# Modulation products in two and four pieces, beside the history units and the attention scores

### Which function is being tuned?

```python
c_act = jax.nn.silu(c)
mod = c_act @ w_ada[layer] + b_ada[layer]          # w_ada: 2048 x 12288
shift1, scale1, gate1, shift2, scale2, gate2 = [m[:, None, :] for m in jnp.split(mod, 6, axis=-1)]
h = _layernorm(x) * (1.0 + scale1) + shift1
mix = _token_mixer(h, w_in[layer], ...)            # attention group and recurrent group
x = _layernorm(ALPHA * x + gate1 * mix, ln1_g[layer], ln1_b[layer])
h = _layernorm(x) * (1.0 + scale2) + shift2
x = _layernorm(ALPHA * x + gate2 * _swiglu(h, w_ffn_in[layer], w_ffn_out[layer]), ...)
```

### What does the change do?

In the attention stage each A unit is cut into four pieces of one column group (16 matmuls) each. A piece is issued on TensorE just ahead of a score product: pieces 0 and 1 in the step ahead of the unit's own step, pieces 2 and 3 in its own step. The unit's step in the table `ADA_ATTN` moves one later. In the history stage and for block 11 the unit is cut into two halves of 32 matmuls: the first half goes after the unit ("I", gr, 4), where the whole unit stood after ("I", gr, 7), and the second after ("I", gr, 6). The results go to columns 256 to 259 of their own PSUM banks (4 and 7), where before they took turns in the banks of the projections. VectorE adds the bias ahead of the second subtraction of the step.

```diff
-ADA_ATTN = {(0, 1): 12, (0, 4): 13, (0, 7): 14, (1, 2): 15, (1, 5): 16, (2, 0): 17, (2, 3): 18, (3, 4): 19}
+ADA_ATTN = {(0, 2): 12, (0, 5): 13, (1, 0): 14, (1, 3): 15, (1, 6): 16, (2, 1): 17, (2, 4): 18, (3, 5): 19}
...
+    for nb in range(8, 24):
+        bank["A", nb] = 7 if nb < 12 else (4 if nb < 20 else 5)
+        before["A", nb] = ("A", nb - 1) if nb not in (8, 12, 20) else None
...
-                for j in range(4):
+                for j in range(lo // 4, hi // 4):
                     for kc in range(16):
-                        mm = pe.matmul(bank[:, j:j + 1], place[:, kc, j * 128:(j + 1) * 128], c_act[:, kc:kc + 1], start=kc == 0, stop=kc == 15)
-                pe_unit.inc(mm, *name)
+                        mm = pe.matmul(bank[:, 256 + j:257 + j], place[:, kc, j * 128:(j + 1) * 128], c_act[:, kc:kc + 1], start=kc == 0, stop=kc == 15)
+                if hi == 16:
+                    pe_unit.inc(mm, *name)
...
             unit("I", gr, 4)
+            if gr > 0:
+                unit("A", 7 + gr, lo=0, hi=8)
             unit("I", gr, 5)
             if gr > 0:
                 ln_tr(6 + 2 * gr)
             unit("I", gr, 6)
+            if gr > 0:
+                unit("A", 7 + gr, lo=8, hi=16)
             unit("I", gr, 7)
             if gr > 0:
                 ln_tr(7 + 2 * gr)
-                unit("A", 7 + gr)
...
         unit("Q", 0, 1, 0)
+        unit("A", 11, lo=0, hi=8)
         unit("Q", 0, 1, 1)
-        unit("A", 11)
+        unit("A", 11, lo=8, hi=16)
...
(in scores(ga, T, pair), after its waits and ahead of its matmuls)
+            s_ = T - 8
+            nxt = (ga, s_ + 1) if s_ < 7 else (ga + 1, 0)
+            if (ga, s_) in ADA_ATTN:
+                unit("A", ADA_ATTN[ga, s_], lo=8 + 4 * pair, hi=12 + 4 * pair)
+            elif nxt in ADA_ATTN:
+                unit("A", ADA_ATTN[nxt], lo=4 * pair, hi=4 + 4 * pair)
...
(at the end of a step)
-                if (ga, s) in ADA_ATTN:
-                    unit("A", ADA_ATTN[ga, s])
...
(VectorE, in add_max(ga, T, pair), ahead of the subtraction)
+            if pair == 1 and (ga, T - 8) in ADA_ATTN:
+                proj("A", ADA_ATTN[ga, T - 8])
```

More of the change, by code:

```diff
@@ L77, in unit_order @@
         put(three, [("F", gr, 1, 0), ("F", gr, 1, 1)] + [("I", gr, T) for T in range(4, 8)])
-        if gr > 0:
-            put(three, [("A", 7 + gr)])
     put(three, [("K", 0, 1, 0), ("K", 0, 1, 1), ("K", 0, 2, 0), ("K", 0, 2, 1)] + [("V", 0, T) for T in range(4, 12)])
     put(three, [("Q", 0, 0, 0), ("Q", 0, 0, 1), ("K", 0, 3, 0), ("K", 0, 3, 1)] + [("V", 0, T) for T in range(12, 16)])
-    put(three, [("Q", 0, 1, 0), ("Q", 0, 1, 1), ("A", 11)])
+    put(three, [("Q", 0, 1, 0), ("Q", 0, 1, 1)])
     for ga in range(4):
@@ L85, in unit_order @@
             put(two, [u[:-2] for u in attn_units(ga, s) if u[-1] == 16])
-            if (ga, s) in ADA_ATTN:
-                put(two, [("A", ADA_ATTN[ga, s])])
     for n in range(8):
@@ L98, in unit_order @@
         last[b] = name
-    for nb in range(20, 24):
-        bank["A", nb] = 5
-        before["A", nb] = ("A", nb - 1) if nb > 20 else None
+    for nb in range(8, 24):
+        bank["A", nb] = 7 if nb < 12 else (4 if nb < 20 else 5)
+        before["A", nb] = ("A", nb - 1) if nb not in (8, 12, 20) else None
     return bank, before
@@ L1774, in proj @@
             else:
-                ins = v.tensor_tensor(out=modfm[:, 4 * ga:4 * ga + 4], in0=bank[:, 0:4], in1=bada[:, 4 * ga:4 * ga + 4], op=ALU.add)
+                ins = v.tensor_tensor(out=modfm[:, 4 * ga:4 * ga + 4], in0=bank[:, 256:260], in1=bada[:, 4 * ga:4 * ga + 4], op=ALU.add)
             v_ev.inc(ins, *name)
@@ L1880, in dve_prog @@
                 proj(*ends[-1])
-                if (ga, s) in ADA_ATTN:
-                    proj("A", ADA_ATTN[ga, s])
         v.wait_ge(v_ev.h, v_ev.at("A", 19))
```

### Where does the old version spend its time?

How to read it: one execution, slowest core, us unless ns; L and a number is a source line. 1 busy time by engine, 2 the same in 40 slices (tenths; PEclk the granted TensorE clock), 3 DMA queues, 4 the chain that set the end, 5 groups by cost and what they waited for, 6 DMA issues and landing times.

```text
span 2081.1 us, 33157 instructions; the slowest of 8 cores (2046.6 to 2081.1 us)
## 1 busy us (share of the span) xinstructions
PE 1854.1 (89%) x12355; PEld 987.1 (47%) x12355; DVE 845.8 (41%) x1425; ACT 608.5 (29%) x1263; POOL 351.4 (17%) x482
## 2 busy tenths in 40 slices
PE   0117999999999999999898899999999999999997
PEld 0115666556565545555443444444444444444443
DVE  4004564367777873555679610010010110033058
ACT  3005543345556664666335500000000001000000
POOL 1130211211111013110103032212222211010100
PEclk9999999988789999999899999999999999999999
DMA  9999798858676339552969699998867775975765
GB/s 234 152 153 182 113 129 152 111 80 128 90 110 96 56 42 114 62 66 34 195 216 153 117 107 147 116 117 96 85 64 74 81 80 77 185 155 102 132 181 210
DMA packets 270541, 249.42 MB, mean 120 GB/s; under 512 B 10448, under 2 KB 252592, under 8 KB 265008
## 3 DMA queue, kind: packets, MB, share of 16 engines
q0 software_dynamic: 249216, 167.80, 66.8%
q1 hardware_dynamic: 21168, 79.50, 11.6%
HBM read 391.91 MB, written 23.12 MB: 199 GB/s over the span
## 4 chain that ended last, share of the span: by engine, by line
PE 72%; DMA 11%; DVE 7%; ACT 4%; issue 4%; POOL 1%; another core or an unknown queue 1%; DVEq 0%; ACTq 0%; POOLq 0%
PE pp_S L1174 13%; PE pp_ps L1174 13%; PE pp_ps L730 9%; DMA sb_slot<-w_ada 7%; PE pp_ps L734 6%; PE pp_H L1188 5%; PE pp_S L1188 5%; PE pp_ps L1188 4%; PE pp_ps L1097 3%; PE pp_S L730 2%; DVE sb_sS L1836 2%; PE pp_S L1097 2%; PE pp_S L734 2%; DMA sb_slot<-w_f 2%; DMA sb_adaX<-w_ada 2%
## 5 line engine op out<-in xcount | busy, mean ns | idle before, releaser
L1174 PE MATMUL pp_S<-sb_h2T,sb_slot 128*128 128x512 bf16 x1408 | 313.3, 381 | 11.1 <-ACT sb_h2T L1232 7.4
L1174 PE MATMUL pp_ps<-sb_h2T,sb_slot 128*128 128x512 bf16 x1408 | 311.1, 379 | 0.0
L1174 PEld LDWEIGHTS pp_S<-sb_h2T,sb_slot 128*128 128x128 bf16 x1408 | 137.8, 98 | 177.8 <-issue 14.9
L1174 PEld LDWEIGHTS pp_ps<-sb_h2T,sb_slot 128*128 128x128 bf16 x1408 | 137.6, 98 | 165.7
L425 POOL DMA_DIRECT2D sb_slot<-w_f x176 | 130.6, 781 | 429.7 <-PE pp_ps L1174 400.4
L730 PE MATMUL pp_ps<-sb_hT,sb_half 128*128 128x512 bf16 x592 | 157.6, 418 | 0.0
L747 PE MATMUL pp_H<-sb_c_act,sb_slot 128*128 128x1 bf16 x512 | 14.8, 165 | 152.6 <-DMA sb_slot<-w_ada 152.6
L1232 ACT ACTIVATE sb_P<-sb_sS,sb_nmx 128x640 bf16<-128x640 f32 x128 | 105.0, 820 | 109.7 <-DVE sb_nmx L1841 109.6
L2051 DVE TENSOR_TENSOR sb_actT<-sb_sgb,pp_S 128x512 bf16<-128x512 f32 x44 | 30.2, 687 | 260.6 <-PE pp_S L1174 260.6
L2051 DVE TENSOR_TENSOR sb_actT<-sb_sgb,pp_ps 128x512 bf16<-128x512 f32 x44 | 30.2, 687 | 259.9 <-PE pp_ps L1174 259.9
L730 PE MATMUL pp_ps<-sb_hT,sb_slot 128*128 128x512 bf16 x528 | 122.9, 389 | 11.1 <-ACT sb_th L1232 7.2
(11 more groups left out here) (212 smaller groups left out, 2547.8 us busy)
## 6 DMA issues: line engine op xcount, KB each, us to landing
sb_slot<-w_f POOLq DMA_DIRECT2D x176, 256.0 KB, 15.9
sb_slot<-w_ada POOLq DMA_DIRECT2D x80, 512.0 KB, 18.0
sb_ringE<-w_f POOLq DMA_DIRECT2D x44, 512.0 KB, 8.8
sb_xb<-xs SPq DMA_DIRECT2D x16, 1024.0 KB, 17.2
sb_slot<-w_in POOLq DMA_DIRECT2D x64, 256.0 KB, 14.5
sb_half<-w_in POOLq DMA_DIRECT2D x64, 256.0 KB, 12.1
sb_slot<-w_o POOLq DMA_DIRECT2D x20, 512.0 KB, 14.0
sb_x1p<-xs SPq DMA_DIRECT2D x8, 1024.0 KB, 12.9
```

The source lines that it names most:

```text
L1174: mm = pe.matmul(ps[b_ + part], slot16[i][:, kc, part * 256 + c0:part * 256 + c0 + 128], h2T[:, kc, th_ * 512:(th_ + 1) * 512], start=kc = ...
```

### How fast was the old version?

| | before |
|---|---|
| median of 3 runs | 2075.09 us (2069.04 to 2075.25) |
| the profiled execution: its own time | 2082.6 us |
| the profiled execution: span of the slowest core (core 0) | 2081.1 us |
| spans of the other cores | 2046.6 to 2078.1 us |
| PE busy | 1854.1 us (89%) |
| DVE busy, ACT busy | 845.8 us (41%), 608.5 us (29%) |
| mean granted TensorE clock, core 0 | 0.968 of full |
| w_ada load into the shared buffer: median from issue to landing | 18.0 us for each of its four DMAs of 512 KB |

### Faster or slower?

Slower: a run takes 2.5% more time than it did.

The changed kernel took 2125.72 us (median of 4 runs, 2115.95 to 2132.31), against 2073.64 us before (2069.04 to 2075.25): a ratio of 1.0254, with a 95% interval of 1.0235 to 1.0272, so 52 us slower. The profiled execution took 2115.95 us; its slowest core was core 1, with a span of 2114.4 us. In some executions of any kernel here a pair of cores or a whole die has a lower granted clock and takes longer; the ratios leave out the clearly slow ones, the medians do not, so a ratio and the two medians may differ a little.

The account below looks back on a forecast made before the run. The prediction took TensorE, paced by its clock and its waits for weights, to bound both stages; -11 (clock) +11 (block 12) +3 +3 (blocks 9, 10) +2 (blocks 13 to 18) = +8 us gave 2083 us, range 2067 to 2096 us.

Parts of the forecast that it names:

- early waits for weights: First pieces of blocks 9, 10 and 12 to 18 come earlier while weights land when they did: +11, +3, +3, +2 us.
- The clock, forecast at -11 us: Short pieces between denser matmuls avoid clock dips: about 3 us at block 8, 1.5 at four later blocks, 1 at 9 and 10.
- Block 12, forecast at a wait of 14.5 us: First piece stands ahead of scores begun at 408.75 us, weights landed at 423.5 us; wait grows from 3.66 us, 11 us more.
- Blocks 9 and 10, forecast at 3 us more each: History stage: block 10's first half, due near 320.4 us, waits about 5 us, 2 replacing existing waits; block 9 alike, 3 us.
- Blocks 13 to 18, forecast at 2 us in all: Attention stage: gap from last piece to next first piece shrinks to some 17 us, about one load; cost 2 us in all.

### Why was the prediction wrong?

**What the change costs, and why.** The changed kernel is 52 us slower because the first piece of nearly every block is asked for before its weights have landed. On the slowest core TensorE waited 63.3 us for them, against 5.8 us on the same core before. The eight cores waited 36.4 to 63.3 us, and their spans rise in the same order, from 2075.9 to 2114.4 us: 27 us more of waiting goes with 38 us more of time, in part because the clock is low behind the waits. The mean span rose by 30 us (2064.1 to 2094.0 us); the kernel's time is that of the core that waits longest. Take the loads of blocks 9 to 18 out of both kernels and the order turns round: 2044.15 us for the cut units and 2062.23 us for the whole ones. Leave the loads in, cut only the attention stage's units, and move the first pieces one step later (two pieces ahead of each score product of the unit's own step): 2074.90 us against 2076.53 us before, where the same with quarter pieces that began a step early took 2103.39 us.

**The direction and the mechanism were right, the size was not.** The prediction said that the clock would give back 11 us and that early waits for weights would cost 19 us, 8 us in all, 2083 us with a range up to 2096 us. The measured loss is 52 us, outside the range. What failed is the price of the early waits: the landing time at blocks 9 and 10, put too early, and the length of a load at blocks 13 to 18, put too short. The clock's gain, counted beside these waits, did not come either. Term by term:

- *The clock, forecast at -11 us.* Without waits for weights the idea was sound. Over the ten-microsecond windows from 240 to 820 us, the whole units without loads lost 10.3 us to the clock (the sum of one minus PEclk, core 5) and the cut units 0.0 us (core 2), close to the 11 us forecast. Over all eight cores it was 11.9 us (6.8 in the history stage, 5.1 in the attention stage) against 0.2 us. The cut was worth 18 us, though, and the other 6 us were not in the prediction: they are waits of TensorE on ScalarE, 5.5 to 3.0 us ahead of the transposes of the history rows and 11.4 to 8.2 us ahead of those of the probabilities. That the pieces fill these waits is the likely reason, and not tested by itself. The step that failed here is that the gain was counted in full beside the waits, though the prediction gave it only where no wait comes in. In the changed kernel it did not appear: the mean granted clock from 240 to 820 us was 0.93 to 0.96 on its eight cores, and 0.96 to 0.98 on cores 2 to 7 before. TensorE idles through the waits and starts behind each long one at half clock: 8 matmuls took 3.60 us after the wait of block 12, and 1.89 us a moment later.
- *Block 12, forecast at a wait of 14.5 us.* It was 16.2 us, and 14.2 to 16.2 us on the eight cores. This wait was read from a place in the timeline and a landing that the trace stated, and it held.
- *Blocks 9 and 10, forecast at 3 us more each (at block 10 a wait of 5 us).* They waited 11.9 and 12.4 us. The step that failed is the landing time: it was taken from the windows up to which the DMA engines were still busy, 324 to 326 us for block 10, whose last DMA landed at 328.5 us. The last of the four DMAs of a block is what the unit waits for. Before the change, the last DMA of block 9 took 30.0 us from its issue near 259.5 us, so it landed near 289.5 us, and the unit ran at 291.64 us: only 2 us of slack, to be set against a first half that the order of the units moved some 9 us forward. And the forward move was larger than the program's order says, since the load is released by the end of a history group, and the unit, the idle time and the slow matmuls that used to stand behind that point were gone. The need came 26 us after the release (254.86 to 280.84 us) where it had come 40 us after (251.33 to 291.64 us).
- *Blocks 13 to 18, forecast at 2 us in all.* They waited 22.8 us in five waits (2.5 to 6.9 us). The gap of 17 us between the last piece and the next first piece was right; the step that failed is the load, put at 17 us as well. From the release of block 13 to its first piece it took 23.5 us (462.3 to 485.8 us), and 19 to 22 us for the next four. One block, 18, landed inside the gap and did not wait.

**After the change the history stage is paced by its loads.** GpSimd issues the next 8 MB (in f32: two sets of projection weights and one block of w_ada) when a history group ends, so the distance between these issues is the length of a group. In the kernel before (core 0; the number at the end is GpSimd's idle time and what ended it):

```profile
289.30 5.93 POOL L425 DMA_DIRECT2D sb_half<-w_in  x8 [29.07 <-PE pp_ps L734]
295.15 3.04 POOL L425 DMA_DIRECT2D sb_slot<-w_ada  x4
327.24 2.97 POOL L425 DMA_DIRECT2D sb_half<-w_in  x4 [29.05 <-PE pp_ps L734]
```

In the changed kernel (core 1):

```profile
254.86 5.94 POOL L423 DMA_DIRECT2D sb_slot<-w_in  x8 [27.92 <-PE pp_S L733]
260.71 3.05 POOL L423 DMA_DIRECT2D sb_slot<-w_ada  x4
303.22 5.93 POOL L423 DMA_DIRECT2D sb_half<-w_in  x8 [39.46 <-PE pp_S L733]
```

In the changed kernel without the loads of blocks 9 to 18 (core 2):

```profile
250.12 5.94 POOL L423 DMA_DIRECT2D sb_slot<-w_in  x8 [27.91 <-PE pp_S L735]
284.38 5.93 POOL L423 DMA_DIRECT2D sb_half<-w_in  x8 [28.32 <-PE pp_S L735]
```

A group took 37.9 us before (289.30 to 327.24), 48.4 us after (254.86 to 303.22), and 34.3 us with the cut and without these loads. The 8 MB took 37.9 us to land after (254.86 to 292.78), the same as a whole group of before. With whole units and without these loads a group took 37.2 and 37.8 us, so before the change it was the computation that set the 37.9 us, and the unit stood at the one place where load and computation ended together. With the first half in front of three history units, those units and their transposes run after the load and no longer beside it: 38 us of load plus 10 us of work gives the 48 us.

**The clock behind a wait.** PEclk was 0.54 in the ten microseconds of block 12's wait, and the next 8 matmuls of 512 columns took 3.60 us, where 8 more took 1.89 us. The Trainium skill's page "TensorE: Matmul & The Clock Gate", section "HAM oscillation — how this bites in real kernels", describes a kernel in which each wait for a DMA lets the clock fall, so that the next stretch of matmuls starts slow. The trace agrees.

**What stays open.** Why a load of one block took 13.3 us at block 18 on core 1 (666.64 to 679.94 us) and 19.1 to 23.4 us at blocks 13 to 17 was not tried. Behind each of the slower five another load followed in the queue, and behind block 18 none; other cores were loading at those times as well. Why some cores wait nearly twice as long as others was not settled either. And the units' own PSUM banks were not tested apart from the cut; in the attention stage without the loads, TensorE's longest total behind VectorE was 0.5 us with whole units and with cut ones alike, so the banks show no large effect there.

### What carries over to other kernels?

Cutting a block of work to place its pieces between others moves the time at which its first piece is due, and with one buffer also the time at which the next load may start: the gap from last piece to next first piece has to hold a whole load, read as the landing of its last DMA. Where the load is released by the same stretch of work that the pieces are mixed into, put the first piece as late as the whole unit was, since every microsecond saved in that stretch is a microsecond less for the load. Leaving the loads out of both kernels shows in one pair of runs what the placement is worth by itself.

### What did the runs show of the hardware?

A train of 64 matmuls with one moving column took 1.74 us (27 ns each), and the granted clock fell behind some of these trains though TensorE had hardly been idle. In the kernel before without the loads, where no wait for weights was near, a unit in the attention stage and the matmuls about it read as follows in the timeline (core 5):

```profile
558.74 0.44 PE L912 MATMUL pp_H<-sb_ident_b,sb_P 128*128 128x128 bf16 x5 [0.34 <-ACT sb_P L1234]
...
559.13 1.74 PE L697 MATMUL pp_ps<-sb_c_act,sb_slot 128*128 128x1 bf16 x64
560.80 0.69 PE L896 MATMUL pp_S<-sb_kT,sb_qT 64*128 64x128 bf16 x4
561.43 3.21 PE L736 MATMUL pp_ps<-sb_half,sb_hT 128*128 128x256 bf16 x16
...
568.17 1.91 PE L736 MATMUL pp_ps<-sb_half,sb_hT 128*128 128x256 bf16 x16
```

The first 16 wide matmuls took 3.21 us where 16 of the same shape later took 1.91 us. The one wait near the train was 0.34 us. It did not happen each time: on this core the clock fell behind two of the attention stage's eight trains, and behind each of the four of blocks 8 to 11. Ahead of the trains of blocks 8 to 10 stand transposes with a wait of about 1.5 us; ahead of that of block 11 TensorE had 32 matmuls of 512 columns without a wait, and behind it one of 0.52 us. With the train cut to 32 matmuls between history units and 16 ahead of the scores, the mean granted clock of both stages was 1.00. The cut also moved the pieces away from those transposes. The runs don't part the two, nor do they show how short a train must be.

The time from issue to landing of the same kind of DMA (512 KB of w_ada) varied widely: in the changed kernel the last one of block 9 took 29.7 us from issue to landing behind 4 MB of other weights and the rest of its block, that of block 13 took 21.2 us with another load behind it, and the last two of block 18 took 10.2 us (median) with no other load in the queue behind them.
